# Packed tables, row squares on GpSimd, and attention ahead of the gate projections in a decoder block on eight cores

**Profile.** One profiled execution on the slowest core, in us unless ns is written; L12 is line 12 of the kernel. 1 busy time (PEld: TensorE's weight loads), 2 busy tenths in 40 slices (PEclk: granted clock), 3 DMA queues, 4 the chain that ended last, 5 costly groups with the idle time before them and its releaser, 6 DMA issues.

```text
span 399.3 us, 3107 instructions; the slowest of 8 cores (392.3 to 399.3 us)
## 1 busy us (share of the span) xinstructions
PE 261.5 (65%) x972; PEld 107.1 (27%) x972; DVE 218.3 (55%) x463; ACT 104.8 (26%) x290; POOL 81.1 (20%) x81
## 2 busy tenths in 40 slices
PE   2229969969999975788242755837565185666664
PEld 2229869435424321344000100101100020100011
DVE  0956331685729279243179966894346943344334
ACT  3040120200311221133214322253321443222324
POOL 5000001000000000004231633425323154322200
PEclk9999756969657999599655855567555576555556
DMA  7999989999993999999999999999999999999991
GB/s 185 324 335 341 314 227 328 337 351 346 339 349 121 361 310 332 349 341 348 340 346 344 332 312 346 345 341 346 335 346 338 336 307 345 343 341 341 346 359 74
DMA packets 20012, 127.76 MB, mean 320 GB/s; under 512 B 3078, under 2 KB 3926, under 8 KB 5018
## 3 DMA queue, kind: packets, MB, share of 16 engines
q0 software_dynamic: 9360, 67.11, 49.0%
q1 hardware_dynamic: 10344, 60.30, 45.4%
q10 hardware_dynamic: 292, 0.16, 0.1%
HBM read 127.30 MB, written 0.26 MB: 319 GB/s over the span
## 4 chain that ended last, share of the span: by engine, by line
DMA 42%; PE 31%; DVE 16%; ACT 4%; issue 3%; SPq 1%; POOL 1%; DVEq 0%; POOLq 0%
DMA raw<-in_expert_uv,eidx 32%; PE bank L802 24%; PE bank L853 7%; DMA latw<-in_lat_w 6%; DMA ring<-in_wstream 5%; DVE raw L779 4%; DVE mod L544 3%; POOL raw L364 1%; ACT wd L509 1%; SPq L320 1%; ACT wg L505 1%; ACT L487 1%; DVE cand L747 1%; DVE cand L750 1%; PE bank L975 1%
## 5 line engine op out<-in xcount | busy, mean ns | idle before, releaser
L802 PE MATMUL bank<-raw,wd 128*64 128x512 f32 x256 | 112.2, 992 | 88.1 <-ACT wd L509 87.8
L779 DVE SCALAR_TENSOR_TENSOR raw<-raw,xn2d 128x1024 f32<-128x1024 f32 x64 | 77.7, 1224 | 88.1 <-DMA raw<-in_expert_uv,eidx 87.9
L364 POOL DMA_INDIRECT raw<-in_expert_uv,eidx x63 | 71.6, 1136 | 236.5 <-DVE eidx L754 121.2
L544 DVE SCALAR_TENSOR_TENSOR mod<-ring,csm,mod 128x512 f32<-128x512 f32 x96 | 72.1, 751 | 21.4 <-DMA ring<-in_wstream 18.7
L802 PEld LDWEIGHTS bank<-raw,wd 128*64 128x64 f32 x256 | 19.9, 197 | 179.5 <-ACT wd L509 168.8
L501 ACT ACTIVATE gel<-actv 128x1 f32<-128x1 f32 x64 | 12.9, 201 | 134.5 <-DVE raw L779 134.5
L802 PE MATMUL bank<-ring,xw 128*64 128x512 f32 (+1 forms) x80 | 25.3, 694 | 0.7 <-DMA ring<-in_wstream 0.7
L509 ACT ACTIVATE wd<-fold,wg 128x64 f32<-128x64 f32 x64 | 22.2, 348 | 2.1
L505 ACT ACTIVATE wg<-gate,gel 128x1 f32<-128x1 f32 x64 | 18.8, 294 | 2.1
L802 PE MATMUL bank<-ones,mod 128*128 128x1 f32 x32 | 7.4, 354 | 15.1 <-DVE mod L544 15.1
L853 PE MATMUL bank<-latw,xa 128*128 128x160 f32 x64 | 14.2, 383 | 2.7 <-DMA latw<-in_lat_w 2.7
(11 more groups left out here) (178 smaller groups left out, 248.0 us busy)
## 6 DMA issues: line engine op xcount, KB each, us to landing
ring<-in_wstream SPq DMA_DIRECT2D x50, 1024.0 KB, 17.5
xa<-in_xa SPq DMA_DIRECT2D x2, 1024.0 KB, 25.5
latw<-in_lat_w SPq DMA_DIRECT2D x2, 832.0 KB, 28.7
wq<-in_q_up SPq DMA_DIRECT2D x1, 1024.0 KB
key_sb<-in_keys SPq DMA_DIRECT2D x1, 1024.0 KB, 13.9
raw<-in_expert_uv,eidx POOLq DMA_INDIRECT x63, 19.7
xw<-in_xw SPq DMA_DIRECT2D x1, 320.0 KB, 4.7
wkT<-in_k_upT SPq DMA_DIRECT2D x1, 256.0 KB
```

Of the source, the lines that this page charges most:

```text
L364: nc.gpsimd.indirect_dma_start(raw[:, n % NB].rearrange("p a d -> p (a d)"), None, expert_uv, index).then_inc(s_got[n % NB], 16)
L544: last = v.scalar_tensor_tensor(m, ring[:, ring_slot("A", i), k, :], csm[:, 1, 4 * kh + k:4 * kh + k + 1], m, ALU.mult, ALU.add)
L779: v.scalar_tensor_tensor(raw[:, n % NB, 0, :], raw[:, n % NB, 0, :], 1.0, xn2d[:].rearrange("p e n -> p (e n)"), ALU.mult, ALU.mult, accum ...
L802: return nc.tensor.matmul(o, l, r, start=bool(first), stop=bool(last))
```

**Timings so far.**

| what | value |
|---|---|
| time, median of 3 runs | 402.6 us (401.7 to 408.15) |
| profiled execution, span of the slowest core | 399.3 us |
| spans of the eight cores | 392.3 to 399.3 us |
| TensorE / weight load / VectorE busy | 65% / 27% / 55% |
| ScalarE / GpSimd busy | 26% / 20% |
| moved by DMA | 127.76 MB, mean 320 GB/s |
| share of the chain that ended last: DMA / TensorE / VectorE | 42% / 31% / 16% |

**Task.**

```python
mod = silu(c) @ w_ada + b_ada
shift1, scale1, gate1, shift2, scale2, gate2 = split(mod, 6)
xn = rmsnorm(h, g_pre1) * (1 + scale1) + shift1
x_pool, q_lat, kv_lat, k_rope, gate_a, gate_b = split(xn @ w_in)
y_pool = multiscale_pool(x_pool, w_group, pool_scale) @ w_pool_o
y_mla = latent_attention(q_lat, kv_lat, k_rope, ...) @ w_mla_o
merged = sigmoid(gate_a) * y_pool + sigmoid(gate_b) * y_mla
h = h + gate1 * rmsnorm(merged @ w_out, g_post1)
xn2 = rmsnorm(h, g_pre2) * (1 + scale2) + shift2
# 8 heads, the 16 best of 128 * 128 experts each; act = gelu(xn2 . u[e])
y2 = peer(xn2, w_query, sub_keys1, sub_keys2, expert_u, expert_v)
h = h + gate2 * rmsnorm(y2, g_post2)
```

**Patch.** The fifteen small tables and the three gain rows come in packed transfers (`tab`, `keep`, `rows`), with the key up-projection `wkT` beside them, each with a semaphore of its own; they are issued right behind A7, ahead of W0 and W1. The window of x is issued behind A0, each half of the latent weights behind its half of x, and the column of c comes together with the first gain, from ScalarE's queue. The squares of x are added over the eight chunks by seven GpSimd additions, so that TensorE sums them with 4 matmuls instead of 64. The pool projection (W0, W1), all gate half steps and A8 to A15 are moved behind the attention steps, and A16 to A19 behind the first residual sum. Nothing is changed from the query projection on. The diff, cut to its core:

```diff
-STREAM = [("A", i) for i in range(4)] + [("W", 0)] + [("A", i) for i in range(4, 8)] + [("W", 1)]
+STREAM = [("A", i) for i in range(A_ROWS)] + [("W", 0), ("W", 1)]
 X_AFTER = (("A", 3), ("A", 5))
-LAT_AFTER = (("W", 0), ("A", 7))
+TABLES_AFTER = ("A", A_ROWS - 1)
 for _i in range(W_GATE, W_PO, 2):
...
+TAB = {}
+TABW = 0
+for _name, _n in (("wq", 2 * HEADS * P), ("rope_k", 2 * KCH * ROPE), ("wgr", POOL_G * P), ("wv", HEADS * VH),
+                  ("band", POOL_G * TOK), ("gkv", KV_LORA), ("rope_q", TOK), ("psc", POOL_G), ("gq", 2), ("place", 1)):
+    TAB[_name] = slice(TABW, TABW + _n)
+    TABW += _n
+KEEPW = 2 * P + TOPK
+ROWW = SEQ + 3 * D
...
-            sp.dma_start(csm[:, 0, :], c_col).then_inc(s_c, 16)
-            sp.dma_start(xw[:], xw_in).then_inc(s_xw, 16)
             for j, (kind, b) in enumerate(STREAM):
                 if j >= RING:
...
                     sp.wait_ge(s_ada if k0 == "A" else s_wused, b0 + 1)
                 sp.dma_start(ring[:, j % RING, :, :], wstream[j].rearrange("p (k n) -> p k n", k=4)
                              ).then_inc(s_ring[j % RING], 16)
-                for dst, src, after, loaded in ((xa, xa_in, X_AFTER, s_x), (latw, lat_w, LAT_AFTER, s_lat_w)):
-                    if (kind, b) in after:
-                        i = after.index((kind, b))
-                        k = slice(4 * i, 4 * i + 4)
-                        sp.dma_start(dst[:, k, :], src[:, k, :]).then_inc(loaded[i], 16)
-                if (kind, b) == ("W", 1):
-                    sp.dma_start(gkv[:], g_kv.to_broadcast([P, KV_LORA])).then_inc(s_tab, 16)
-                    for dst, src in TABLES:
-                        sp.dma_start(dst, src).then_inc(s_tab, 16)
+                if j == 0:
+                    sp.dma_start(xw[:], xw_in).then_inc(s_xw, 16)
+                if (kind, b) in X_AFTER:
+                    i = X_AFTER.index((kind, b))
+                    k = slice(4 * i, 4 * i + 4)
+                    sp.dma_start(xa[:, k, :], xa_in[:, k, :]).then_inc(s_x[i], 16)
+                    sp.dma_start(latw[:, k, :], lat_w[:, k, :]).then_inc(s_lat_w[i], 16)
+                if (kind, b) == TABLES_AFTER:
+                    sp.dma_start(tab[:], tab_in).then_inc(s_tab, 16)
+                    sp.dma_start(wkT[:], k_upT).then_inc(s_wk, 16)
+                    sp.dma_start(keep[:], keep_in).then_inc(s_keep, 16)
+                    sp.dma_start(rows[:], row_in).then_inc(s_rows, 16)
                 if (kind, b) == ("A", A_ROWS + 5):
-                    for i, src in enumerate((g_post1, g_pre2, g_post2)):
-                        sp.dma_start(gains[:, i, :], src).then_inc(s_gains, 16)
                     sp.dma_start(h[:], x_rows).then_inc(s_row, 16)
...
-            for k in range(ND):
-                pool.wait_ge(s_modc, 2 * (k // 4) + 2)
-                nc.gpsimd.tensor_copy(shift_bc[:, k, :], mcol[:, 1, k:k + 1].to_broadcast([P, P])).then_inc(s_sbc, 1)
...
+            for half in range(2):
+                for k in range(4 * half, 4 * half + 4):
+                    if k == 0:
+                        continue
+                    pool.wait_ge(s_sqx, k + 1)
+                    if k >= 2:
+                        pool.wait_ge(s_sqs, k - 1)
+                    nc.gpsimd.tensor_tensor(sqx[:, 0, :], sqx[:, 0, :], sqx[:, k, :], ALU.add).then_inc(s_sqs, 1)
+                pool.wait_ge(s_modc, 2 * half + 2)
+                for k in range(4 * half, 4 * half + 4):
+                    nc.gpsimd.tensor_copy(shift_bc[:, k, :], mcol[:, 1, k:k + 1].to_broadcast([P, P])).then_inc(s_sbc, 1)
...
-            act.wait_ge(*multiplied(W_POOL + 1))
-            a.activation(xpool[:], bank[6][0:WIN, :], ACT.Copy).then_inc(s_xps, 1)
             act.wait_ge(s_var, 3)
             a.activation(kss[:], kss[:], ACT.Sqrt).then_inc(s_std, 1)
             act.wait_ge(s_var, 4)
             a.activation(rq[:], rq[:], ACT.Sqrt).then_inc(s_std, 1)
-            act.wait_ge(s_kvtr, 1)
-            a.activation(kvT[:], bank[2][:], ACT.Copy).then_inc(s_kvT, 1)
             act.wait_ge(s_qup, 1)
             a.activation(qh[0:NOPE], bank[4][0:NOPE, :].rearrange("p (h t) -> p h t", h=HEADS), ACT.Copy, scale=SM_SCALE
                          ).then_inc(s_QT, 1)
-            act.wait_ge(s_yp, 1)
-            for g in range(POOL_G):
-                last = a.activation(ypT[:, g, :], bank[6][:, (POOL_G + g) * TOK:(POOL_G + g + 1) * TOK], ACT.Copy,
-                                    scale=psc[:, g:g + 1])
-            last.then_inc(s_ypT, 1)
+            act.wait_ge(s_kvtr, 1)
+            a.activation(kvT[:], bank[2][:], ACT.Copy).then_inc(s_kvT, 1)
             act.wait_ge(s_qap, 1)
             a.activation(qa[:], bank[5][:].rearrange("p (h t) -> p h t", h=HEADS), ACT.Copy).then_inc(s_qa, 1)
+            act.wait_ge(*multiplied(W_POOL + 1))
+            a.activation(xpool[:], bank[6][0:WIN, :], ACT.Copy).then_inc(s_xps, 1)
             for p in range(PAIRS):
                 act.wait_ge(s_max, p + 1)
                 a.activation(pr[:, p, :], bank[2 + p][:], ACT.Exp, bias=nmax[:, p:p + 1], accum_out=rsum[:, p:p + 1]
...
                 act.wait_ge(s_ptr, p + 1)
                 a.activation(prT[:, :, p, :], bank[2 + p][:].rearrange("p (c t) -> p c t", c=KCH), ACT.Copy
                              ).then_inc(s_pta, 1)
+            act.wait_ge(s_yp, 1)
+            for g in range(POOL_G):
+                last = a.activation(ypT[:, g, :], bank[6][:, (POOL_G + g) * TOK:(POOL_G + g + 1) * TOK], ACT.Copy,
+                                    scale=psc[:, g:g + 1])
+            last.then_inc(s_ypT, 1)
...
             for half in range(2):
                 if half:
-                    for i in range(4, 7):
-                        ada_block(i)
+                    ada_block(4)
+                    ada_block(5)
                     ada_columns(2)
+                    ada_block(6)
                     ada_block(7)
                     dve.wait_ge(s_rss, 1)
...
                 dve.wait_ge(s_kvp, i + 1)
                 v.scalar_tensor_tensor(lat[:, i, :], bank[2 + i][:, 0:KVR], rrow[:, i:i + 1], kvbias[:],
                                        ALU.mult, ALU.add).then_inc(s_lat, 1)
-            dve.wait_ge(s_bias_rows, 16)
-            ada_block(8)
-            ada_block(9)
-            dve.wait_ge(s_tab, 16 * N_TAB)
+            dve.wait_ge(s_tab, 16)
             dve.wait_ge(s_qsum, 1)
             dve.wait_ge(s_kss, KCH)
             mean(kss[:], kss[:], KV_LORA)
...
             v.tensor_tensor(rtmp[:, 0], kr, rope_k_sb[:, 0], ALU.mult)
             v.tensor_tensor(rtmp[:, 1, :, 0:HR], kr[:, :, HR:ROPE], rope_k_sb[:, 1, :, 0:HR], ALU.mult)
             link(v.tensor_tensor(rtmp[:, 1, :, HR:ROPE], kr[:, :, 0:HR], rope_k_sb[:, 1, :, HR:ROPE], ALU.mult))
-            dve.wait_ge(s_std, 3)
-            link(v.reciprocal(kss[:], kss[:]))
-            for i in range(KCH):
-                last = scaled(kvr[:, i, :], lat[:, i, 0:KV_LORA], kss[:, i:i + 1], gkv[:])
-            last.then_inc(s_kvr, 1)
-            four = [t.unsqueeze(2).to_broadcast([P, KCH, 4, ROPE]) for t in (rtmp[:, 0], rtmp[:, 1])]
-            v.tensor_tensor(kr4[:], four[0], four[1], ALU.add).then_inc(s_kr4, 1)
             dve.wait_ge(s_std, 4)
+            v.reciprocal(kss[:], kss[:])
             link(v.reciprocal(rq[:], rq[:]))
             for i in range(2):
                 last = scaled(qlT[:, i, :], qlT[:, i, :], gq[:, i:i + 1], rq[:])
             last.then_inc(s_qn, 1)
-            dve.wait_ge(s_krtr, 1)
-            v.tensor_copy(krT[NOPE:P, :], bank[3][NOPE:P, :]).then_inc(s_krT, 1)
-            ada_block(10)
-            ada_block(11)
+            for i in range(KCH):
+                last = scaled(kvr[:, i, :], lat[:, i, 0:KV_LORA], kss[:, i:i + 1], gkv)
+            last.then_inc(s_kvr, 1)
+            four = [t.unsqueeze(2).to_broadcast([P, KCH, 4, ROPE]) for t in (rtmp[:, 0], rtmp[:, 1])]
+            v.tensor_tensor(kr4[:], four[0], four[1], ALU.add).then_inc(s_kr4, 1)
             dve.wait_ge(s_qup, 1)
             rot = [NOPE, P]
             v.scalar_tensor_tensor(qh[rot[0]:rot[1]], bank[4][rot[0]:rot[1], :].rearrange("p (h t) -> p h t", h=HEADS),
                                    SM_SCALE, rope_q_sb[rot[0]:rot[1], :].unsqueeze(1).to_broadcast([P - NOPE, HEADS, TOK]),
                                    ALU.mult, ALU.mult).then_inc(s_qrot, 1)
-            dve.wait_ge(s_band, 1)
-            v.tensor_copy(mx[:], bank[6][:, 0:POOL_G * TOK].rearrange("p (g t) -> p g t", g=POOL_G)).then_inc(s_mx, 1)
-            ada_block(12)
-            ada_block(13)
+            dve.wait_ge(s_krtr, 1)
+            v.tensor_copy(krT[NOPE:P, :], bank[3][NOPE:P, :]).then_inc(s_krT, 1)
             dve.wait_ge(s_keypos, 1)
-            link(v.tensor_scalar(mask[:], bank[7][:], place[:], -1e30, ALU.is_gt, ALU.mult))
+            link(v.tensor_scalar(mask[:], bank[7][:], place, -1e30, ALU.is_gt, ALU.mult))
             for p in range(PAIRS):
```

(226 more changed lines are left out.)

75 lines of the change are left out of this document (32 added, 43 removed).

**After the run.** Run time went up by 5.3%.

The changed kernel took 422.95 us (median of 4 runs, 421.65 to 423.61), beside 402.15 us (4 runs, 400.33 to 408.15: the three given above and one more) for the kernel before. The ratio is 1.053, 95% interval 1.047 to 1.059: the change made the kernel slower by 5.3%. The forecast was 399.7 us.

The account below looks back on a forecast made before the run. The prediction took the amount moved to bound the kernel. Its terms, 3.4 (first dip) + 1 (packing) - 1.5 (second dip, 8 instead of 6.5), made 3 us less; it predicted 399.7 us, range 391 to 408.

Parts of the forecast that it names:

- The kernel is bound by what it moves, and time is lost only in dips: Whole kernel: 127.76 MB at 345 GB/s take 370 us of 399.3; the rest is mostly start, end and two dips.
- The first dip goes: Slice six, 227 GB/s, beside the row-square matmuls: A7 used at about 45 us instead of 59, 3.4 us back.
- W0 and W1 come free at 74 to 77 us: Ring behind the scores, which end near 71 us: two freed blocks give 6 us more of transfers, to 80 us.
- Attention takes 30 to 36 us: Latents to ctxT: from 52 to about 86 us, without the ring wait, gate steps and A8 to A14.
- the hole is 8 us: Second dip, moved to attention's end: the ring refills from 88 us, so 8 us lost instead of 6.5.
- Packing takes away most of the packets under 512 B: Small table transfers: most packets under 512 B go, worth at most 1 us.
- A first fetch that comes earlier is worth little: First expert fetch, at 183.6 us before: may start some 3 us earlier, but into busy queues, giving little.
- The strongest way to the other side: Attention, all latency, ends only near 98 us: 10 us more of empty queues, about 411 us; slower by over 2%: 0.15.

**Why the prediction was wrong.**

It was wrong in direction and by 23 us. The weights come in blocks of 1 MB through a ring of eight slots; W blocks are used by TensorE, A blocks by VectorE, and a slot is free again when its block has been used. The main cause of the loss is the new order of the work around attention: with the old order around attention put back, and all else left as changed, the kernel took 401.35 us, 1.004 times the kernel before, against 1.053 for the whole change. The blocks whose use was moved behind the scores or behind the whole of attention held all eight slots of the ring, and the transfers nearly stopped from 74 to 116 us (12, 156, 43 and 223 GB/s in four slices of 10.5 us), 28.9 us of transfer time.

The prediction, point by point:

- *The kernel is bound by what it moves, and time is lost only in dips.* Right to within some 6 us: in six kernels with spans from 393 to 422 us, the span less the transfer time lost in dips was 387 to 393 us. All moved 127.8 MB, and with six of the eighteen blocks moved behind attention used early the kernel was faster (412.02 us) although its attention ended 4 us later than in the changed kernel.
- *The first dip goes, 3.4 us back, as the 64 row-square matmuls leave the chain.* The dip went: slice six rose from 227 to 336 GB/s. The sum behind A7 began at 47.95 us, where it began at 59.26 us before; the estimate had been A7 used at about 45 us. The 64 are instructions in the trace, two to each of the 32 float32 matmuls of the program; the changed program has 4, and 8 instructions. That the row squares alone filled the dip is not shown, as they were not changed alone.
- *W0 and W1 come free at 74 to 77 us, so that transfers go on to 80 us.* Missed; this is one of the two steps that failed. The scores ended at 83.9 us, not near 71, and the pool projection behind them at 90.7 us. The prediction gives no sum for its 71 us; of the scores it had on record only the group of 8 matmul instructions on kvT and qa, 8.3 us, and there are as many again on krT and qh (16 instructions, 16.11 us in the old chain, 11.7 us in the new one). And from 60 to 80 us TensorE, busy without a gap, was granted a clock of 0.50, 1.2 of 2.4 GHz. The query up-projection took 7.09 us there, against 3.79 us before the change, where the granted clock was 1.00.
- *Attention takes 30 to 36 us, from 52 to about 86 us, and the hole is 8 us.* Missed, the other failed step, and the term that turned the sign: 47 us were measured, from 55 to 102.3 us, and a lost time of 28.9 us. The forecast took the old stretch of 61 us and subtracted what had stood between the steps, among it the 18.0 us of waiting for a ring block. But TensorE was busy for 13.8 of these 18 us, and some 8 of them went into attention's own work, which the new order still has to do: two groups of transposes, the token positions and the query up-projection (lines below). Of the seven blocks A8 to A14, which it also took off at 3.0 us each, only one stood on the old chain, so that its terms do not add up to its estimate. The rest of the miss is the lower clock, and the softmax: the pool projection stands on TensorE between scores and transposes, and ScalarE's copy of its output stands ahead of the exponentials, so the first of these came at 92.65 us although its maximum was there at 81.2 us. The shares of clock and order in the 47 us were not tried one by one.
- *Packing takes away most of the packets under 512 B, at most 1 us.* The count is wrong: 3078 fell to 2179. As for the size, with the old order put back both around attention and for A16 to A19, what is left of the change (packing, GpSimd additions, the new stream order and the split of the latent steps) made the kernel 0.4% faster (0.996, 0.992 to 0.9997), so packing alone is not measured. The Trainium skill, page "DMA: Bandwidth & Descriptors", section "Specifications", puts the smallest transfer for full rate at 512 B; here 899 fewer packets under that size left the steady rate where it was, 330 to 350 GB/s, so no run here shows it.
- *A first fetch that comes earlier is worth little.* Right, and shown: with only the use of A16 to A19 put back ahead of the first residual sum it came 5.5 us earlier and the time was the same (1.055 against 1.053).
- *The strongest way to the other side: attention ends near 98 us, and 411 us.* The right mechanism. Attention ended at 102.3 us, and the alternative still missed that the queues had already stood empty from about 74 to 87 us, before W0 was used. It deserved far more than a chance of 0.15: the estimate of attention's end, a difference of long stretches, was 16 us off, and only 12 us lay between it and this case (86 and 98 us).

The lines behind the last misses. Before the change: TensorE during the wait for the ring block, the scores, and the clock of the wait and of the query up-projection.

```profile
78.29 18.00 DMA ring<-in_wstream
...
82.97 1.09 PE L916 MATMUL bank<-ident,kvr 128*128 128x128 f32 x4 [3.59 <-DVE kvr L532]
83.86 1.06 PE L920 MATMUL bank<-ident,kr 128*128 128x128 f32 x4
84.84 2.07 PE L802 MATMUL bank<-token,ones 1*128 1x512 f32 x2
86.84 5.13 PE L802 MATMUL bank<-ring,xw 128*64 128x512 f32 x16
91.91 3.79 PE L802 MATMUL bank<-qlT,wq 128*128 128x64 f32 x32
...
103.73 16.11 PE bank L802 x16
...
78.29:96.29 18.00, 13.81 (x68) 8.07 (x67) 13.15 (x28) 1.54 (x4) 0.00 (x0) 0.81 0.99 341
91.90:95.70 3.80, 3.79 (x34) 3.65 (x32) 1.01 (x2) 0.00 (x0) 0.00 (x0) 1.00 1.00 330
```

**What to carry to other kernels.**

In a kernel that streams weights through a ring in a fixed order, a block that is moved to a later use keeps its slot, and the stream stops when all slots hold such blocks, as it did here from about 74 us. Before critical work is put ahead of filler work, compare its length with what the ring holds at that time (here 8 blocks, about 24 us of transfers, against 47 us of attention). If the transfers are busy everywhere else, as here, a shorter chain brings little (a first fetch 5.5 us earlier brought nothing), and nearly every microsecond of hole is paid (19.0 us more lost, a span 22.5 us longer), so the filler work is best placed where it keeps slots coming free. Write the duration of a critical stretch down operation by operation, in its new order and at the clock it will get, and not as the old stretch less what was taken out: a wait that is taken out may have covered work that stays.

**What the runs showed that was not expected.**

**VectorE's multiply-adds are slower beside the GpSimd additions.** The seven additions take 1.4 us each (9.8 us in all), and while three of them ran, VectorE's block of four multiply-adds took 4.89 us, against 3.10 us for the block in the same place before the change; one multiply-add at 40.56 us took 1.84 us. Before the change none of the 96 took more than 0.753 us. The kernel before, then the changed kernel:

```profile
21.52 3.10 DVE L544 SCALAR_TENSOR_TENSOR mod<-ring,csm,mod 128x512 f32<-128x512 f32 x4
...
22.63 4.89 DVE L554 SCALAR_TENSOR_TENSOR mod<-ring,csm,mod 128x512 f32<-128x512 f32 x4
24.03 4.61 POOL L360 TENSOR_TENSOR sqx<-sqx 128x512 f32<-128x512 f32 x3 [17.84 <-ACT sqx L403]
...
35.97 5.87 POOL L360 TENSOR_TENSOR sqx<-sqx 128x512 f32<-128x512 f32 x4 [5.20 <-ACT sqx L403]
...
40.56 1.84 DVE mod L554
```

Over all 96 multiply-adds the busy time rose from 72.1 us to 75.9 us. VectorE still had 14.2 us of waiting for ring blocks, so the price is small beside the 11.1 us of row squares that stood on the old chain. No run took the additions out alone. The Trainium skill, page "GPSIMD Engine Reference", section "1. Specifications", says that GpSimd shares its memory interfaces with VectorE and contends with VectorE instructions that have two SBUF inputs; this one reads `ring` and `mod`, and the trace agrees, with 4.89 us against 3.10 us.

**The worth of one move depends on the others.** Using A16 to A19 behind the residual sum changed nothing in the full change (1.053 with it, 1.055 without), and cost 0.8% once the order around attention was put back (1.004 with it, 0.996 without). With them late, slices eighteen to twenty stood at 221, 294 and 295 GB/s; with them early at 337, 352 and 337. In the full change there is no such dip: slices seventeen to twenty of 10.5 us stood at 342, 347, 340 and 320 GB/s. A likely reason is that the stream, behind by the hole, had free slots still to fill at that time; this was only argued.

**One gap stays open.** The kernel with both old orders put back has no dip in slices 2 to 20 and should by the sum of dips be 9.9 us shorter than the kernel before. It is 5.9 us shorter in the profiled span (393.4 against 399.3 us) and 2.7 us in the medians. The profile shows where the difference of 4.0 us lies: the last two slices moved 264 and 30 GB/s, where they moved 359 and 74 GB/s before, which by the same formula is 3.9 us more lost. Why more of the end passes with little moved was not tried.
